# Output projection: the last two weight pieces per tile in one accumulation, squares in two parts, the last tiles' scaling spread over three engines

### What is the reference?

```python
out = jnp.concatenate([y_ssd, y_sc], axis=-1) @ w_out      # (tokens, 4096) @ (4096, 2048)
u = u + out                                               # residual, float32
y = u * lax.rsqrt(jnp.mean(u * u, axis=-1, keepdims=True) + EPS) * final_norm_w
```

### What was edited?

In the order of TensorE, piece 6 now runs for tiles 0 to 4, then piece 7 for tiles 0 to 4, then piece 6 and then piece 7 for tiles 5 to 7. Both pieces of a tile accumulate in the same bank, so VectorE adds the two halves in one step and the sums of piece 6 are gone. The square of columns 0 to 1535 is taken as soon as piece 5 has been added, and that of columns 1536 to 2047 after the last sum; the mean joins the two. For tiles 5 to 7 the scaling is split: GpSimd multiplies columns 0 to 1535 by the norm weight, and VectorE columns 1536 to 2047; then ScalarE scales columns 0 to 1023 by the reciprocal root and VectorE columns 1024 to 2047, and each half is written by a transfer of its own. The final step of tile 4 now follows its sum at once, ahead of the sample tile's, and that of tile 5 follows the sum of tile 6.

```diff
@@ -1277,9 +1278,13 @@
         PIECES = [(512 * dc, 512, 16 * half, 16) for dc in range(4) for half in range(2)]
         TILES = [(128, xs[1040 + 128 * i:1040 + 128 * (i + 1), :], y_own[128 * i:128 * (i + 1), :], i) for i in range(8)]
         TILES += [(16, xsm, y_smp, None)]
-        MAIN = [(p, ti) for p in range(8) for ti in range(8)]
+        GROUPS = [[(p, ti)] for p in range(6) for ti in range(8)] + [[(6, ti), (7, ti)] for ti in range(8)]
+        GROUP_OF = {step: n for n, steps in enumerate(GROUPS) for step in steps}
+        MAIN = [(p, ti) for p in range(6) for ti in range(8)]
+        MAIN += [(p, ti) for tiles in (range(5), range(5, 8)) for p in (6, 7) for ti in tiles]
         SMP_BEHIND = [7, 3, 3, 3, 3, 3, 3, 3]
-        FINALS = [0, 1, 2, 3, 8, 4, 5, 6, 7]
+        FINALS = [0, 1, 2, 3, 4, 8, 5, 6, 7]
+        LAST_TILES = (5, 6, 7)
 
         def piece(p):
             b = (p + 1) % 2
@@ -1317,7 +1322,8 @@
             ins.then_inc(*pe_out(p, 8))
 
         def out_pe(e):
-            for n, (p, ti) in enumerate(MAIN):
+            for p, ti in MAIN:
+                n = GROUP_OF[p, ti]
                 col0, width, kt0, nkt = PIECES[p]
                 i = TILES[ti][3]
                 W = piece(p).rearrange("p (k c) -> p k c", k=nkt)
@@ -1329,14 +1335,14 @@
                     e.wait_ge(*dve_zn.at("tile", 15))
                 elif n == 5:
                     e.wait_ge(*dve_norm.at("mean", 0))
-                elif n >= 6:
-                    e.wait_ge(*dve_out.at("sum", *MAIN[n - 6]))
+                elif n >= 6 and (p, ti) == GROUPS[n][0]:
+                    e.wait_ge(*dve_out.at("sum", *GROUPS[n - 6][-1]))
                 if (p, ti) == (1, 0):
                     e.wait_ge(*dve_norm.at("tile", 15))
                 for k in range(nkt):
                     kt = kt0 + k
                     lhsT = (post[kt] if kt < 16 else ysc[kt - 16])[:, OWN0 + 128 * i:OWN0 + 128 * (i + 1)]
-                    ins = e.matmul(bank(n % 6), lhsT=lhsT, rhs=W[:, k, :], start=(k == 0), stop=(k == nkt - 1))
+                    ins = e.matmul(bank(n % 6), lhsT=lhsT, rhs=W[:, k, :], start=(k == 0 and p != 7), stop=(k == nkt - 1 and p != 6))
                 ins.then_inc(*pe_out(p, ti))
                 if (p, ti) == (0, 4):
                     rows_pe(e, 3)
@@ -1363,11 +1369,17 @@
                 e.dma_start(out=out_acc[ti][0:R, :], in_=usrc).then_inc(*d_res[ti].dma())
             for ti in FINALS:
                 R, usrc, ydst, i = TILES[ti]
-                e.wait_ge(*dve_out.at("final", ti))
-                e.dma_start(out=ydst, in_=out_acc[ti][0:R, :]).then_inc(*d_y.dma(ti))
+                if ti in LAST_TILES:
+                    e.wait_ge(*dve_out.at("final", ti))
+                    e.dma_start(out=ydst[:, 1024:2048], in_=out_acc[ti][:, 1024:2048]).then_inc(*d_y.dma("right", ti))
+                    e.wait_ge(*act_out.at("final", ti))
+                    e.dma_start(out=ydst[:, 0:1024], in_=out_acc[ti][:, 0:1024]).then_inc(*d_y.dma(ti))
+                else:
+                    e.wait_ge(*dve_out.at("final", ti))
+                    e.dma_start(out=ydst, in_=out_acc[ti][0:R, :]).then_inc(*d_y.dma(ti))
 
         def out_add_dve(e, p, ti):
-            n = 8 * p + ti
+            n = GROUP_OF[p, ti]
             col0, width, kt0, nkt = PIECES[p]
             R = TILES[ti][0]
             oa = out_acc[ti][0:R, col0:col0 + width]
@@ -1390,46 +1402,87 @@
 
             return dve_out.at("sample", 3, 3) if ti == 8 else dve_out.at("sum", 7, ti)
 
+        def out_scale_pool(e, ti):
+
+            if ti == LAST_TILES[0]:
+                e.wait_ge(*d_gf.at())
+            else:
+                e.wait_ge(*pool_out.at(ti - 1))
+            e.wait_ge(*act_out.at("square", ti, 0))
+            e.tensor_tensor(out=out_acc[ti][:, 0:1536], in0=out_acc[ti][:, 0:1536], in1=gfbc[:, 0:1536], op=ALU.mult).then_inc(*pool_out(ti))
+
+        def out_scale_dve(e, ti):
+            e.wait_ge(*act_out.at("square", ti, 1))
+            e.tensor_tensor(out=out_acc[ti][:, 1536:2048], in0=out_acc[ti][:, 1536:2048], in1=gfbc[:, 1536:2048], op=ALU.mult).then_inc(*dve_out("scale", ti))
+
         def out_final_dve(e, ti):
             R = TILES[ti][0]
-            at = 2 + FINALS.index(ti) % 2
-            sscol = ss[0:R, at:at + 1]
-            e.wait_ge(*act_out.at("square", ti))
-            e.tensor_scalar(out=sscol, in0=sscol, scalar1=1.0 / D, scalar2=EPS, op0=ALU.mult, op1=ALU.add).then_inc(*dve_out("mean", ti))
+            left, right = sso[0:R, ti, 0:1], sso[0:R, ti, 1:2]
+            e.wait_ge(*act_out.at("square", ti, 1))
+            e.tensor_scalar(out=right, in0=right, scalar1=left, scalar2=D * EPS, op0=ALU.add, op1=ALU.add).then_inc(*dve_out("mean", ti))
+            if ti in LAST_TILES:
+                out_scale_dve(e, ti)
             e.wait_ge(*act_out.at("root", ti))
-            e.reciprocal(out=sscol, in_=sscol).then_inc(*dve_out("rstd", ti))
+            e.reciprocal(out=right, in_=right).then_inc(*dve_out("rstd", ti))
             if ti == 0:
                 e.wait_ge(*d_gf.at())
             e.wait_ge(*dve_out.at("rstd", ti))
-            e.scalar_tensor_tensor(out=out_acc[ti][0:R, :], in0=out_acc[ti][0:R, :], scalar=sscol, in1=gfbc[0:R, :],
-                                   op0=ALU.mult, op1=ALU.mult).then_inc(*dve_out("final", ti))
+            if ti in LAST_TILES:
+                e.wait_ge(*pool_out.at(ti))
+                e.wait_ge(*dve_out.at("scale", ti))
+                e.tensor_scalar(out=out_acc[ti][:, 1024:2048], in0=out_acc[ti][:, 1024:2048], scalar1=right, scalar2=None, op0=ALU.mult).then_inc(*dve_out("final", ti))
+            else:
+                e.scalar_tensor_tensor(out=out_acc[ti][0:R, :], in0=out_acc[ti][0:R, :], scalar=right, in1=gfbc[0:R, :],
+                                       op0=ALU.mult, op1=ALU.mult).then_inc(*dve_out("final", ti))
 
         def out_dve(e):
-            for p in range(1, 8):
+            for p in range(1, 6):
                 for ti in range(8):
                     out_add_dve(e, p, ti)
-                    if p == 7 and ti >= 1:
-                        out_final_dve(e, ti - 1)
                     if p % 2 and ti == SMP_BEHIND[p]:
                         out_sample_dve(e, p // 2)
-                    if p == 7 and ti == 4:
-                        out_final_dve(e, 8)
+            for ti in range(8):
+                out_add_dve(e, 7, ti)
+                if ti != 0 and ti != 5:
+                    out_final_dve(e, ti - 1)
+                if ti == 4:
+                    out_sample_dve(e, 3)
+                    out_final_dve(e, 4)
+                    out_final_dve(e, 8)
             out_final_dve(e, 7)
+
+        def out_square_act(e, ti, part, done):
+            R = TILES[ti][0]
+            cols = slice(1536, 2048) if part else slice(0, 1536)
+            if done is not None:
+                e.wait_ge(*act_out.at("square", *done))
+            e.activation(out=jrow[0:R, cols], in_=out_acc[ti][0:R, cols], func=AF.Square, accum_out=sso[0:R, ti, part:part + 1]).then_inc(*act_out("square", ti, part))
 
         def out_act(e):
             e.wait_ge(*d_rows[0].at(2))
             e.wait_ge(*d_rows[1].at(3))
-            for n, ti in enumerate(FINALS):
+            done = None
+            for ti in range(8):
+                e.wait_ge(*dve_out.at("sum", 5, ti))
+                out_square_act(e, ti, 0, done)
+                done = (ti, 0)
+            for ti in FINALS:
                 R = TILES[ti][0]
-                sscol = ss[0:R, 2 + n % 2:3 + n % 2]
-                e.wait_ge(*summed(ti))
-                if n >= 2:
-                    e.wait_ge(*dve_out.at("final", FINALS[n - 2]))
-                if n >= 1:
-                    e.wait_ge(*act_out.at("square", FINALS[n - 1]))
-                e.activation(out=jrow[0:R, :], in_=out_acc[ti][0:R, :], func=AF.Square, accum_out=sscol).then_inc(*act_out("square", ti))
+                right = sso[0:R, ti, 1:2]
+                if ti == 8:
+                    e.wait_ge(*dve_out.at("sample", 3, 3))
+                    out_square_act(e, ti, 0, done)
+                    done = (ti, 0)
+                else:
+                    e.wait_ge(*dve_out.at("sum", 7, ti))
+                out_square_act(e, ti, 1, done)
+                done = (ti, 1)
                 e.wait_ge(*dve_out.at("mean", ti))
-                e.activation(out=sscol, in_=sscol, func=AF.Sqrt).then_inc(*act_out("root", ti))
+                e.activation(out=right, in_=right, func=AF.Sqrt, scale=1.0 / D).then_inc(*act_out("root", ti))
+                if ti in LAST_TILES:
+                    e.wait_ge(*dve_out.at("rstd", ti))
+                    e.wait_ge(*pool_out.at(ti))
+                    e.activation(out=out_acc[ti][:, 0:1024], in_=out_acc[ti][:, 0:1024], func=AF.Copy, scale=right).then_inc(*act_out("final", ti))
 
 
         def tensor_program(e):
@@ -1697,6 +1750,8 @@
             sc_sum_pool(e, 15)
```

(5 more changed lines are left out.)

### What did one profiled run look like?

How to read it: one execution, slowest core, us unless ns; L and a number is a source line. 1 busy time by engine, 2 the same in 40 slices (tenths; PEclk the granted TensorE clock), 3 DMA queues, 4 the chain that set the end, 5 groups by cost and what they waited for, 6 DMA issues and landing times.

```text
span 1396.8 us, 24688 instructions; the slowest of 8 cores (1382.7 to 1396.8 us)
## 1 busy us (share of the span) xinstructions
PE 1296.8 (93%) x8714; PEld 768.8 (55%) x8714; DVE 861.2 (62%) x1791; ACT 582.5 (42%) x1067; POOL 184.3 (13%) x217
## 2 busy tenths in 40 slices
PE   4899999999998999998999799999989988999994
PEld 2455555666665555555656456665656643444442
DVE  5478785465576656765588986756667256321227
ACT  5497773486444554553454234333333210000014
POOL 0100000000011211121661111211111110000000
PEclk9899999999999999999999999999999999999997
DMA  8976644343031132127468698998997548333416
GB/s 231 179 151 135 143 80 82 62 76 63 14 61 33 31 52 40 31 35 153 86 137 160 137 192 177 194 181 186 191 204 152 127 99 263 66 61 61 84 38 245
DMA packets 74111, 163.90 MB, mean 117 GB/s; under 512 B 3885, under 2 KB 41493, under 8 KB 68773
## 3 DMA queue, kind: packets, MB, share of 16 engines
q0 software_dynamic: 20160, 81.93, 35.3%
q1 hardware_dynamic: 53018, 80.01, 19.0%
q10 hardware_dynamic: 812, 0.38, 0.1%
HBM read 217.44 MB, written 27.32 MB: 175 GB/s over the span
## 4 chain that ended last, share of the span: by engine, by line
PE 68%; DVE 14%; issue 6%; DMA 6%; ACT 4%; DVEq 0%; SPq 0%; POOL 0%; ACTq 0%; POOLq 0%
PE ps L469 46%; PE ps L1339 13%; DMA s_Sf<-scr 3%; DMA ssm_smp<-s_post 3%; DVE s_post L992 2%; DVE s_post L1066 1%; DVE s_gi L850 1%; DVE s_gi L1110 1%; DVE s_post L835 1%; PE ps L343 1%; DVE s_junk L995 1%; DVE s_Sf L870 1%; PE ps L686 1%; DVE s_big L1158 1%; PE ps L690 1%
## 5 line engine op out<-in xcount | busy, mean ns | idle before, releaser
L469 PE MATMUL ps<-s_big,s_Wp 128*128 128x352 bf16 x4992 | 767.0, 315 | 26.8 <-DVE s_tsb L1177 12.6
L469 PEld LDWEIGHTS ps<-s_big,s_Wp 128*128 128x128 bf16 x4992 | 489.9, 99 | 294.5 <-issue 32.2
L536 DVE SCALAR_TENSOR_TENSOR s_big<-s_big,s_cvec 128x1040 f32<-128x1040 f32 (+1 forms) x132 | 173.1, 1312 | 40.8 <-ACT s_big L510 31.2
L448 POOL DMA_DIRECT2D s_Wp<-w_cols x124 | 66.9, 541 | 693.3 <-PE ps L469 655.4
L469 PE MATMUL ps<-s_post,s_Wp 128*128 128x512 bf16 x640 | 145.2, 386 | 3.4 <-DVE s_post L330 2.6
L992 DVE SCALAR_TENSOR_TENSOR s_post<-s_Sf,s_smp_f,s_post 128x128 f32<-128x128 f32 x256 | 99.2, 388 | 57.7 <-DMA s_Sf<-scr 36.6
L1339 PE MATMUL ps<-s_Wp,s_gi 128*128 128x512 bf16 x512 | 113.5, 383 | 4.0 <-DVE s_gi L1110 4.0
L1339 PE MATMUL ps<-s_Wp,s_post 128*128 128x512 bf16 x512 | 111.8, 379 | 0.0
L995 DVE SCALAR_TENSOR_TENSOR s_junk<-s_post,s_Sf 128x128 f32<-128x128 f32 x256 | 91.3, 357 | 28.8 <-DVE s_post L992 0.5
L469 PEld LDWEIGHTS ps<-s_post,s_Wp 128*128 128x128 bf16 x640 | 62.6, 99 | 77.5 <-issue 8.8
L981 ACT ACTIVATE s_post<-s_post,s_smp_f 128x128 f32<-128x128 f32 x256 | 86.8, 391 | 36.4 <-DMA s_post<-sssm 31.3
(11 more groups left out here) (247 smaller groups left out, 1295.7 us busy)
## 6 DMA issues: line engine op xcount, KB each, us to landing
s_Wp<-w_cols POOLq DMA_DIRECT2D x124, 512.0 KB, 7.6
ssm_smp<-s_post SPq DMA_DIRECT2D x16, 1024.0 KB, 9.3
s_Wp<-w_out POOLq DMA_DIRECT2D x7, 2048.0 KB, 13.3
s_gi<-xs SPq DMA_DIRECT2D x12, 1024.0 KB, 9.5
s_Sf<-scr SPq DMA_DIRECT2D x16, 512.0 KB, 13.9
s_big<-xs SPq DMA_DIRECT2D x6, 1024.0 KB, 22.6
y_own<-s_big SPq DMA_DIRECT2D x6, 1024.0 KB, 3.9
s_Sf<-xs SPq DMA_DIRECT2D x2, 1024.0 KB, 12.1
```

Of the source, the lines that this page charges most:

```text
L448: e.dma_start(out=Wp[:, 2048 * s:2048 * (s + 1)], in_=w_cols[col_tile(col)]).then_inc(*d_w[s].dma(j))
L469: ins = e.matmul(bank(bk)[:, 0:c1 - c0], lhsT=Wslot[s][:, kt, :], rhs=src[:, kt, c0:c1], start=(kt == 0), stop=(kt == 15))
L536: e.scalar_tensor_tensor(out=acc[rb][:, lo:hi], in0=raw[rb][:, i + lo:i + hi], scalar=cw(i, ct), in1=acc[rb][:, lo:hi], op0=ALU.mult, op1= ...
```

### What were the times without the change?

| | us |
|---|---|
| time, median of 3 runs (lowest to highest) | 1399.39 (1398.93 to 1399.48) |
| the profiled execution's own time | 1398.36 |
| its span on the slowest core, core 3 | 1396.8 |
| spans of the 8 cores | 1382.7 to 1396.8 |
| TensorE busy on core 3 | 1296.8 (93%) |
| VectorE busy on core 3 | 861.2 (62%) |
| ScalarE busy on core 3 | 582.5 (42%) |

### What was expected?

TensorE was taken to set the pace up to the last matmul, VectorE behind it. Last sum at about 1379, chain to 1385.1, a 3.9 us write and a second issue gave span end 1389.2; predicted time 1391.5 us, range 1389.0 to 1394.3.

### Faster or slower?

The kernel now needs 0.61% less time.

The changed kernel took 1390.66 us (median of 6 runs, 1387.51 at the lowest), beside 1397.95 us for the kernel before (6 runs). The ratio is 0.9939, with a 95% interval of 0.9921 to 0.9957, so 6 to 11 us less. Two disturbed executions (1429.78 and 1487.81 us) are in the median of the changed kernel, but not in the ratio; its other four took 1387.51 to 1390.81 us.

A forecast was written before the change was run, and what follows sets the result against it.

The forecast's parts named there:

- VectorE, not TensorE, set the end: Behind the last matmul, VectorE needs 3.67 us per tile against TensorE's 3.5, so the last sum comes only at 1385.72.
- TensorE's last matmul stays near 1379 us: End of TensorE's work: the change leaves that work as it is, so the last matmul still ends near 1379.
- The final steps of tiles 0 to 4 and of the sample tile are through at about 1371: VectorE before tile 5's sum at 1372: these steps fit until about 1371, so the 6.7 us backlog is gone.
- The last final step: After the last sum at about 1379: tile 6's step takes 2.4 us, tile 7's square waits until 1382.7, chain ends near 1385.1.
- A write of 3.9 us and a second issue: After the last scaling near 1385.1: a 3.9 us write and a second issue bring the span's end to about 1389.2.
- GpSimd's passes of 2.7 us cost nothing: GpSimd's three passes, some 2.7 us each, run from 1322 on, long before they are needed, so they cost nothing.
- Piece 7's load: Needed 18.3 us after issue, instead of 28.7; it took 12.3. Landing over 10 us late would give about 1403 us.
- The span ends at 1389.2: End of the whole span: about 1389.2, 7.6 us earlier than before, with the kernel's time predicted at 1391.5 us.

### Why was the prediction right?

The prediction was 1391.5 us (range 1389.0 to 1394.3), faster; measured were 1390.66 us and a ratio of 0.9939 (0.9921 to 0.9957). The main cause is the order of TensorE's last work: while it runs piece 6 for tiles 5 to 7, for 10.5 us, VectorE gets no new sum and can finish tiles 0 to 4 and the sample tile. With the new order and the shared bank alone, without the split squares and scaling, the span ended 11.4 us after the last matmul, where it ended 17.8 us after it before the change and 9.9 us with all of it. So the order gives about 6.4 of the 8.0 us, and these 8.0 us lie within the 6 to 11 us by which the time fell. The bank has no visible part in them: with a bank and a sum of its own for each piece, and the rest of the change kept, the last scaling ended 0.06 us later. The order also puts tile 4's final step ahead of the sample tile's; no run has this alone.

How VectorE came to be so late shows in the timeline of the kernel before, core 3:

```profile
1350.09 13.98 PE L1339 MATMUL ps<-s_Wp,s_gi 128*128 128x512 bf16 x64
...
1364.00 1.04 PE L1315 MATMUL ps<-s_Wp,s_ysn 128*16 128x512 bf16 x16
...
1364.90 0.68 DVE L1377 TENSOR_TENSOR s_big<-s_big,ps 128x512 f32<-128x512 f32 x1
...
1368.58 3.03 DVE L1387 TENSOR_TENSOR s_smp_f<-s_smp_f,ps 16x512 f32<-16x512 f32 x4
...
1371.64 0.69 DVE L1377 TENSOR_TENSOR s_big<-s_big,ps 128x512 f32<-128x512 f32 x1
...
1375.33 0.13 DVE L1398 TENSOR_SCALAR s_ss<-s_ss 16x1 f32<-16x1 f32 x1
...
1376.11 2.34 DVE L1404 SCALAR_TENSOR_TENSOR s_smp_f<-s_smp_f,s_ss,s_Sf 16x2048 f32<-16x2048 f32 x1
...
1378.38 0.67 DVE L1377 TENSOR_TENSOR s_post<-s_post,ps 128x512 f32<-128x512 f32 x1
```

Tile 3's sum, at 1364.90, was only 0.8 us behind its last matmul (1364.07). Then the sample tile's four sums (1368.58 to 1371.64) and its final step (1375.33 to 1378.38) took 6.1 us of VectorE, while its matmuls held TensorE for 1.0 us (1364.00 to the next tile's start at 1364.97). That is 5.1 of the 6.8 us by which the last sum was late; the last four tiles, at 0.2 us each, add 0.8. Whether it is enough to move the sample tile's steps alone was not run.

- *VectorE, not TensorE, set the end, as its sum and final step cost 3.67 us per tile and TensorE gave a new tile every 3.5 us.* Right in that VectorE was late and by how much, as the 6.8 us were read from the trace. The reason given covers the smaller part of them, 1.6 us; the sample tile, which the prediction does not count here, made the rest. The new order makes room for both: the last sum started 0.11 us after the last matmul, and VectorE had waited 0.97 us for it.
- *TensorE's last matmul stays near 1379 us.* Right: 1378.96 before, 1379.13 after. That the two are so near is in part luck: on the slowest core of the three other kernels that were run it came at 1377.2 to 1377.7.
- *The final steps of tiles 0 to 4 and of the sample tile are through at about 1371, before tile 5's sum at 1372.* Right: 1371.70 and 1372.34, so the slack was only 0.64 us. With the old order, a bank and a sum for each piece, and the splits kept, the last sum again started 5.84 us late, and the time was 0.999 (0.9971 to 1.0009) of that before.
- *The last final step: 2.4 us for tile 6, ScalarE's copy of it holding tile 7's square until 1382.7, the last scaling at 1385.1.* The chain is right and the end is 0.2 us off: the square was through at 1382.64, the last scaling at 1384.93. One term was mis-sized: VectorE's pass over 1024 columns was put at half of the 2.35 us pass, 1.18 us, and took 0.75 us, so tile 6's step on VectorE took 1.9 us and not 2.4. This shortened nothing, as ScalarE held tile 7's square back, and as ScalarE's own half of the scaling, for which the prediction gives no time, took 1.15 us and ended last. That this is nearly the 1.18 us put down for VectorE's half is luck.
- *A write of 3.9 us and a second issue.* Right as a sum: the span ended 4.1 us after the last scaling, as forecast. The 3.9 us were those of a whole tile; the last half landed in 3.5 us.
- *GpSimd's passes of 2.7 us cost nothing.* Mis-sized, but without effect: each took 3.4 us, and they were done 44 us before their first use.
- *Piece 7's load, due 18.3 us after its issue and not 28.7, could come late.* By the starts in the traces it was due after 17.6 us, and after 28.0 before. It landed after 12.3 us, as before the change, and TensorE did not wait.
- *The span ends at 1389.2, the time is 1391.5.* The span ended at 1389.0. For the 2.3 us between the two the prediction names no source; in the profiled executions 1.6 us lay outside the span before and 1.5 us after.

The eight sums that the shared bank saves were given no part in the prediction's sum, rightly. With the eight sums back, the last scaling ended 5.86 us after the last matmul instead of 5.80 us, and VectorE had still waited 0.97 us for the last tile.

### What carries over to other kernels?

Where an engine with a second stage falls behind only at the end, look at what the first engine does in the last stretch: if some outputs can be finished early by reordering it, at no more work, the backlog can go. Here this gave 6.4 us, while splitting the last steps over three engines gave 1.5 us on top, and 1.7 us where the backlog was left (both on the slowest core). Look at everything in the second engine's queue: most of this backlog, 5.1 of 6.8 us, came from the 16 rows of the sample tile, and not from the tiles' own pace. Size such a change from the last matmul of a core to the end of its span; in the changed kernel that tail agreed within 0.6 us on eight cores whose spans differ by 15 us.

### What did the runs show of the hardware?

VectorE scaled 1024 float32 columns by one number per row in 0.753 us, 0.74 ns per column, where its pass with a second tensor as operand (2048 columns, 2.351 us) took 1.15 ns per column. By the Trainium skill, "VectorE: DVE Perf Modes", section "Mode 2×_2P — use both read ports for one tensor", an operation with a single tensor source in SBUF can use both read ports, in float32 too, and one with two tensor sources can't; the trace agrees in direction, with 1.56 times the rate per column, fixed parts included.

GpSimd's product of two tensors took 3.43 to 3.45 us for 1536 columns, 2.2 ns per column. The pass elsewhere in this kernel from which the prediction scaled took 3.61 us for 2048 columns, 1.76 ns per column; its second operand is 32 numbers per row, each repeated 64 times. So the time scaled from it by columns, 2.7 us, was 0.7 us short of a pass whose second operand is a full tensor. The Trainium skill, "GPSIMD Engine Reference", section "3.1 Elementwise — side-by-side cycle accounting", gives 4497 ns for a sum of two float32 tensors of 2048 columns, from which 3.37 us is an estimate for 1536; the trace agrees within 0.1 us.
